# Gate matrix expansion: three of four second-key one-hots built by one comparison, their gates multiplied in on ScalarE

### What does this kernel compute?

```python
sv, si = lax.top_k(sc, PEER_TOPK)
cand = (sv[:, :, 0, :, None] + sv[:, :, 1, None, :]).reshape(t, PEER_HEADS, PEER_TOPK * PEER_TOPK)
cidx = (si[:, :, 0, :, None] * PEER_KEYS + si[:, :, 1, None, :]).reshape(t, PEER_HEADS, PEER_TOPK * PEER_TOPK)
top_v, top_p = lax.top_k(cand, PEER_TOPK)
experts = jnp.take_along_axis(cidx, top_p, axis=-1)
gates = jax.nn.softmax(top_v, axis=-1).astype(h.dtype)
...
act = jax.nn.gelu(jnp.einsum('cd,chkd->chk', xc, u_tab[ec]), approximate=False)
return jnp.einsum('chk,chkd->cd', gc * act, v_tab[ec])
```

### Which lines change?

`ohB` gets four buffers in place of two. For tokens 1 to 3 of a quad VectorE makes one comparison over 3 x 128 columns, which gives ones without gates; token 0 is built as before, comparison and gate in one instruction. ScalarE then multiplies the three one-hots by their gates in place, a scale from `idxT`, and signals `gated_ready`, for which TensorE now waits. ScalarE does this two quads ahead of the copy of a bank. VectorE waits for the quad four earlier to be multiplied on TensorE, where it waited for the one two earlier.

```diff
--- before.py
+++ after.py
@@ -291,7 +291,7 @@
         oh_at = o
         ohA, _ = at("ohA", [4, 4, P], o)
         work, o = at("work", [16, P], o)
-        ohB, _ = at("ohB", [2, 4, P], o)
+        ohB, _ = at("ohB", [4, 4, P], o)
         cand_at = o
         cand, o = at("cand", [8, 256], o)
         pairs, t = at("pairs", [HEADS, PAIRS], cand_at)
@@ -459,6 +459,7 @@
         idxT_full = sem("idxT_full")
         idxT_ready = sem("idxT_ready")
         oh_ready = sem("oh_ready")
+        gated_ready = sem("gated_ready")
         quad_full = sem("quad_full")
         quad_ready = sem("quad_ready")
         tile_expanded = sem("tile_expanded")
@@ -1121,9 +1122,9 @@
                         score_tile(t + (NS + 1))
 
                     def quad(i, u):
-                        pe.wait_ge(oh_ready, l * N_QUAD + t * QUADS + i * 4 + (u + 1))
+                        pe.wait_ge(gated_ready, l * N_QUAD + t * QUADS + i * 4 + (u + 1))
                         for k in range(4):
-                            last = mm(bank(4 + u, k * P, k * P + P), ohA[:, u, k, :], ohB[:, u % 2, k, :],
+                            last = mm(bank(4 + u, k * P, k * P + P), ohA[:, u, k, :], ohB[:, u, k, :],
                                       start=True, stop=True)
                         last.then_inc(quad_full, 1)
 
@@ -1524,11 +1525,35 @@
                             act.wait_ge(g_stored[half], 16 * (l * ND + t))
 
                         st = stg[:, half, :, :, :].rearrange("p b j t -> p (b j) t")
-                        with act.Fori(0, 4) as i:
+
+                        def gate_quad(i, q):
+
+
+                            act.wait_ge(oh_ready, l * N_QUAD + t * QUADS + i * 4 + (q + 1))
+                            for k in range(1, 4):
+                                token = bass.ds(i * 16 + (4 * q + k), 1)
+                                o = ohB[:, q % 4, k, :]
+                                last = A(o, o, ACT.Identity, scale=idxT[:, 2, token])
+                            last.then_inc(gated_ready, 1)
+
+                        def quad_out(i, u):
+
+                            act.wait_ge(quad_full, l * N_QUAD + t * QUADS + i * 4 + (16 * half + u + 1))
+                            nc.scalar.copy(st[:, :, bass.ds(i * 16 + 4 * u, 4)],
+                                           bank(4 + u).rearrange("p (t j) -> p j t", t=4)).then_inc(quad_ready, 1)
+
+                        if half == 0:
+                            gate_quad(0, 0)
+                            gate_quad(0, 1)
+                        with act.Fori(0, 4 - half) as i:
                             for u in range(4):
-                                act.wait_ge(quad_full, l * N_QUAD + t * QUADS + i * 4 + (16 * half + u + 1))
-                                nc.scalar.copy(st[:, :, bass.ds(i * 16 + 4 * u, 4)],
-                                               bank(4 + u).rearrange("p (t j) -> p j t", t=4)).then_inc(quad_ready, 1)
+                                gate_quad(i, 16 * half + u + 2)
+                                quad_out(i, u)
+                        if half:
+                            for u in range(4):
+                                if u < 2:
+                                    gate_quad(3, 16 + u + 2)
+                                quad_out(3, u)
                         act.wait_ge(quad_ready, l * N_QUAD + t * QUADS + 16 * (half + 1))
                         parts = ((0, EARLY), (EARLY, NB)) if final and half == 1 else ((0, NB),)
                         for b0, b1 in parts:
@@ -2128,20 +2153,19 @@
 
                         key = idxT[:, 0, bass.ds(i * 16 + 4 * u, 4)].unsqueeze(2).broadcast_to([P, 4, P])
                         tt(ohA[:, u, :, :], iota.unsqueeze(1).broadcast_to([P, 4, P]), key, ALU.is_equal)
-                        for k in range(4):
-                            token = bass.ds(i * 16 + (4 * u + k), 1)
-                            last = ts_(ohB[:, u % 2, k, :], iota, idxT[:, 1, token], idxT[:, 2, token], ALU.is_equal, ALU.mult)
-                        last.then_inc(oh_ready, 1)
+                        others = idxT[:, 1, bass.ds(i * 16 + (4 * u + 1), 3)].unsqueeze(2).broadcast_to([P, 3, P])
+                        tt(ohB[:, u, 1:4, :], iota.unsqueeze(1).broadcast_to([P, 3, P]), others, ALU.is_equal)
+                        token = bass.ds(i * 16 + 4 * u, 1)
+                        ts_(ohB[:, u, 0, :], iota, idxT[:, 1, token], idxT[:, 2, token], ALU.is_equal, ALU.mult
+                            ).then_inc(oh_ready, 1)
 
                     for u in range(4):
-                        if u >= 2:
-                            dve.wait_ge(quad_full, l * N_QUAD + t * QUADS + (u - 1))
                         onehots(0, u)
                     with dve.Fori(1, P // 16) as i:
                         for u in range(4):
 
 
-                            dve.wait_ge(quad_full, l * N_QUAD + t * QUADS + i * 4 + (u - 1))
+                            dve.wait_ge(quad_full, l * N_QUAD + t * QUADS + i * 4 + (u - 3))
                             onehots(i, u)
                 dve.wait_ge(hhi_ready, l + 1)
                 tt(hT_lo[:, :, D0:T], hT[:, :, D0:T], hT_hi[:, :, :].bitcast(F32), ALU.subtract).then_inc(hlo_ready, 1)
```

### What did one profiled run look like?

How to read it: one execution, slowest core, us unless ns; L and a number is a source line. 1 busy time by engine, 2 the same in 40 slices (tenths; PEclk the granted TensorE clock), 3 DMA queues, 4 the chain that set the end, 5 groups by cost and what they waited for, 6 DMA issues and landing times.

```text
span 4694.8 us, 67028 instructions
## 1 busy us (share of the span) xinstructions
PE 4083.7 (87%) x23702; PEld 3584.3 (76%) x23702; DVE 3542.0 (75%) x6464; ACT 1482.1 (32%) x2065; POOL 2014.6 (43%) x1123
## 2 busy tenths in 40 slices
PE   6889999763799999999888999997448999999996
PEld 5866888753699888988777678887337988889885
DVE  2407447689899999999952263487898999999998
ACT  2226322222333332333232363232223333333331
POOL 1200313000287777877622004120004887778774
PEclk9999999887999999999988999998789999999998
DMA  5220332332699999999853104323228999999996
GB/s 219 108 96 1 135 148 99 131 108 81 223 401 403 383 394 372 408 394 396 329 199 135 51 19 153 130 108 127 84 81 311 403 396 398 393 373 405 389 396 250
DMA packets 334645, 1130.38 MB, mean 241 GB/s; under 512 B 26368, under 2 KB 124720, under 8 KB 277104
## 3 DMA queue, kind: packets, MB, share of 16 engines
q0 software_dynamic: 151168, 552.73, 30.4%
q1 hardware_dynamic: 83312, 519.61, 28.2%
q10 hardware_dynamic: 99968, 55.58, 3.9%
HBM read 1068.30 MB, written 59.51 MB: 240 GB/s over the span
## 4 chain that ended last, share of the span: by engine, by line
DVE 34%; PE 29%; POOL 10%; DVEq 10%; issue 9%; DMA 6%; ACT 2%; ACTq 0%; SPq 0%; POOLq 0%
PE PS L703 8%; DVE acc L2182 6%; DVE ring_lo L2152 5%; POOL got_a L678 5%; POOL got_b L678 5%; PE PS L712 4%; PE PS L713 4%; PE PS L714 4%; DVE ohB L2133 3%; DVEq L2174 3%; DMA ring<-weights 3%; DVE spare L2182 3%; PE PS L707 3%; DVEq L2159 3%; DVE got_b L2179 2%
## 5 line engine op out<-in xcount | busy, mean ns | idle before, releaser
L1509 ACT CAST ring_hi<-ring 128x2048 fp32r<-128x2048 f32 x256 | 489.7, 1913 | 1266.9 <-DMA ring<-weights 1266.9
L678 POOL DMA_INDIRECT got_a<-u_rows,sidx x256 | 426.5, 1666 | 866.0 <-DMA gate_matrix<-stg 768.2
L712 PE MATMUL PS<-hT_hi,ring_hi 128*128 128x384 f32 x2048 | 688.7, 336 | 14.2 <-DVE ring_lo L2152 14.2
L714 PE MATMUL PS<-hT_hi,ring_lo 128*128 128x384 f32 x2048 | 688.3, 336 | 0.0
L713 PE MATMUL PS<-hT_lo,ring_hi 128*128 128x384 f32 x2048 | 687.4, 336 | 0.0
L712 PE MATMUL PS<-ring_hi,W_hi 128*128 128x512 f32 x1536 | 607.5, 396 | 51.3 <-DVE W_lo L2168 51.3
L656 POOL TENSOR_TENSOR ring_lo<-ring,mhi 128x2048 fp32r<-128x2048 f32 x48 | 223.5, 4655 | 902.3 <-ACT mhi L1347 902.3
L713 PE MATMUL PS<-ring_lo,W_hi 128*128 128x512 f32 x1536 | 604.1, 393 | 0.0
L714 PE MATMUL PS<-ring_hi,W_lo 128*128 128x512 f32 x1536 | 604.1, 393 | 0.0
L2152 DVE TENSOR_TENSOR ring_lo<-ring,ring_hi 128x2048 fp32r<-128x2048 f32 x256 | 585.2, 2287 | 0.0
L678 POOL DMA_INDIRECT got_b<-v_rows,sidx x256 | 427.1, 1669 | 160.7 <-DVE acc L2182 90.2
(11 more groups left out here) (365 smaller groups left out, 8497.9 us busy)
## 6 DMA issues: line engine op xcount, KB each, us to landing
ring<-weights SPq DMA_DIRECT2D x444, 1024.0 KB, 7.7
G<-gate_matrix SPq DMA_DIRECT2D x128, 384.0 KB, 9.1
gate_matrix<-stg ACTq DMA_DIRECT2D x10, 4096.0 KB, 15.9
gate_matrix<-stg ACTq DMA_DIRECT2D x2, 3584.0 KB, 18.1
x_wait<-x POOLq DMA_DIRECT2D x2, 2560.0 KB, 23.0
x<-x_wait ACTq DMA_DIRECT2D x10, 512.0 KB, 10.0
lnr<-lnrows POOLq DMA_DIRECT2D x4, 1024.0 KB, 5.1
got_a<-u_rows,sidx POOLq DMA_INDIRECT x256, 9.0
```

The source lines that it names most:

```text
L678: pool.indirect_dma_start(out=got[n % GB], out_offset=None, in_=u_rows[:, :] if phase % 2 == 0 else v_rows[:, :], in_offset=bass.IndirectO ...
L712: mm(out, a_hi, b_hi, start=first, stop=False)
L714: return mm(out, a_lo, b_hi, start=False, stop=final)
L1509: nc.scalar.copy(ring_hi[s][:, :], ring[:, s, :]).then_inc(hi_ready, 1)
```

### What were the times without the change?

| what | us |
|---|---|
| median of 3 runs (4692.81 to 4699.29) | 4697.08 |
| the profiled execution, its own time | 4696.58 |
| span of its trace | 4694.8 |
| VectorE `ohB` L2133 from first to last start | 982.7 to 3552.6 |
| VectorE in 1082 to 1133 (second tile's expansion, 51 us), busy | 49.51 |
| TensorE in the same stretch, busy | 36.63 |
| ScalarE in the same stretch, busy | 17.77 |

### What did the forecast say?

VectorE bounds the quads at 1.63 us before, ScalarE at about 1.47 after. Tiles one and two give about 6.5 us each, tile three loses about 3: 10 us a layer, 20 in all, so 4677 us, range 4646 to 4708.

### What happened to the run time?

Run time went down by 1.1%.

The changed kernel takes 4645.65 us (median of 4, 4644.05 to 4647.86), the kernel before 4698.18 us beside it. The ratio is 0.9891, with a 95% interval of 0.9873 to 0.9908. It is 52.5 us faster, where 20 were forecast, and the time lies just outside the range given. The spans of the two traces, 4694.8 and 4642.2 us, differ by 52.6. The mean granted TensorE clock is 0.944 in both, so the clock does not explain the difference. (In the stretches where experts are picked the clock was lower than given above: 0.53 before from 1037 to 1079 us, and 0.52 after from 1031 to 1069, with TensorE busy for about 1 us.)

The account below looks back on a forecast made before the run.

Parts of the forecast that it names:

- VectorE set the pace, and the change lifts it: Quads before the change: VectorE, without a gap, sets 1.63 us a quad; it would need some 1.32 us after.
- ScalarE becomes the pace setter: Quads after the change: ScalarE at 1.45 to 1.5 us a quad sets the pace, against VectorE's some 1.32.
- ScalarE's price of a quad: ScalarE per quad: 0.59 us copy, overlapping a little, plus three multiplications of 0.28 to 0.32 us: 1.45 to 1.5 us.
- the third tile: Third tile of each layer: loses about 3 us, as ScalarE's casts between its halves, some 6.5 us, add in full.
- 47 + 3 + 6.5 us: Third tile: 32 quads about 47 us at 1.47, some 3 to fill the longer chain, some 6.5 of casts.
- the hand-over between tiles: Ends of tiles one and two: some 5 us of maxima now hidden, ScalarE ends the tile; about 6.5 us gained each.

### Why was the prediction right on the pace setters and wrong in its size?

**The main cause of the outcome.** Two things add up to the 52.5 us. The larger is the move of work: with four `ohB` buffers already there, one merged comparison and three multiplications on ScalarE took the kernel from 4681.3 to 4645.7 us, 36 us, since a quad's pace fell from VectorE's 1.63 us to ScalarE's 1.36. On 192 quads that pace is worth 52 us, and some 16 of them were lost again in the third tiles, where ScalarE's casts now stop TensorE: such a tile took 54.1 us with the buffers alone and 53.3 with the change. The smaller is the deeper buffering: with the two extra `ohB` buffers alone the kernel took 4681.3 us against 4700.2, 19 us less, at an unchanged pace. No run has the move of work with two buffers, so what it is worth without them stays open.

**Right: VectorE set the pace, and the change lifts it.** The forecast read from the gapless VectorE row that a quad costs 1.63 us and that VectorE would need 1.32 after. The trace of after shows 1.32, and with the multiplications on ScalarE left out a quad took 1.33 us.

**Right: ScalarE becomes the pace setter.** With a fourth multiplication on ScalarE the kernel took 4699.3 us, as slow as before, though VectorE did less. Its lead in the changed kernel is smaller than the forecast 0.15 us a quad: 1.35 us against VectorE's 1.33. VectorE runs ahead at its own pace and stops for a buffer only in the third tile's pause (four waits, 13.9 us in the kernel); elsewhere the lag is paid at the end of the tile.

**Wrong: ScalarE's price of a quad, 1.45 to 1.5 us.** This is the step that failed. It measured 1.36. The three multiplications were priced well (0.28 to 0.32 us each forecast, 0.30 measured). The copy was not: the forecast took its printed 0.59 us and allowed for only "a little" overlap, and from its start to the next instruction's it takes 0.46. The trace of before held the answer: after the pause of the third tile, four copies in a row take 2.04 us there, so (2.04 - 0.59) / 3 = 0.48 us from one to the next. The forecast of 1.47 in place of 1.36 is 0.11 us on 192 quads, 21 of the 31 us between the forecast 4677 and the measured 4645.7.

The Trainium skill has the same in "Perfetto Trace Analysis", section "Optimizing Scalar/DVE Operations": profiled latency holds a part that overlaps with the next instruction. By "ScalarE: Activation LUTs", section "What ACT_TABLE_LOAD costs", an activation with immediate scale and bias takes 186 ns plus 0.833 ns an element, each pointer operand adds 93, and neighbours overlap by about 93. With the scale as the one pointer operand that makes 386 and then 293 ns, an estimate by that page; this case's trace agrees, with 384 ns as the shortest duration of a multiplication (the median is 410) and 0.30 us from start to start.

**Missed: what the two extra buffers do by themselves.** The forecast counted four `ohB` buffers only as the means to run ahead of ScalarE. They took away a gap of 2.24 us that VectorE had between a tile's last one-hot and the first maximum, and a wait of 0.5 to 1.5 us for a free `ohB` buffer ahead of each tile's third quad. They also kept VectorE from stopping for ScalarE's three casts between the halves of the third tile, where it had lost 1.8 us. With the two extra buffers alone, the first two tiles of a layer were 3.1 and 3.8 us shorter and the third 2.5, some 9 us a layer.

**Wrong in sign: the third tile.** The forecast let it lose 3 us a layer, and it gained 3.3 (56.6 to 53.3). That the casts would add in full was right: ScalarE's 6.4 us of casts stopped TensorE for 7.0 us, and with the multiplications left out, tile three took 45.3 us. But the quads were cheaper than forecast (0.11 x 32 = 3.5 us). And the forecast's own terms, 47 + 3 + 6.5 us with a loss of 3, put the tile before at 53.5 us, where it took 56.6.

**Right in kind, wrong in size: the hand-over between tiles.** The forecast let a tile end with ScalarE, after 50 us in place of 57, with VectorE's maxima hidden in that time. So it is: VectorE is done with the maxima first and waits 2.0 us for ScalarE. But from a tile's first one-hot to the work behind the maxima it took 48.0 us, where the kernel before took 58.7 and 59.4: the quads were cheaper, though filling and emptying the chain took some 4.5 us in place of 3, and the forecast's 57 counted 5 us of maxima, where a gap of 2.2 and 3.3 us of maxima stand, and no wait for a buffer. So tiles one and two won 10.7 and 11.5 us, where 6.5 were forecast.

### What carries over to other kernels?

Price a chain of small instructions on one engine by the distance from start to start, taken from a place where that engine ran without a gap. Printed durations overlap, on ScalarE here by 0.1 us or more for each instruction, and taking one of them nearly in full hid 21 us of the win. When work moves between two engines, work out both paces for each split: of those measured here, three of four was the best, and the fourth multiplication gave back all. Then look for what else stands in the queue of the engine that takes the work: here its casts cost some 16 us that the paces do not show. Last, ask of each buffer added "for the change" what it does without the change; here it was about a third of the gain.

### What did the runs show of the hardware that was not expected?

With two `ohB` buffers VectorE stood 2.24 us at "issue" between its last one-hot of a tile and the first maximum of the next tile, which stands at the start of the next pass of its loop over the tiles. With four buffers, the same instructions and the same pace, it did not stand at all. The only difference is that the wait ahead of each quad asks for a result two quads older, so it is met long before VectorE gets there.

The traces also hold the packets of a queue that the profile names "instruction", which fetches code; one of 0.01 MB stands at this place. The line of that queue in the DMA view, for the kernel before from 1035.16 to 1035.70 us, and for the one with four buffers alone from 1034.5 to 1035.1:

```profile
q14 instruction: 1, 0.01, 5.9%
...
q14 instruction: 1, 0.01, 4.2%
```

In the kernel before, the packet starts at 1035.17 us, 0.1 us after VectorE's last one-hot has ended, and the maxima start 2.1 us after it; at the other three such places it is 2.0 to 2.1 us, with gaps of 2.06 to 2.15. With two gates on ScalarE it is 2.0 us at all four places, but the packet starts while VectorE still has 1.5 to 1.8 us of one-hots to do, and gaps of 0.27 to 0.51 us are left. With four buffers alone it starts 2.4 us before the maxima, at all four, and no gap is left. In the changed kernel there is neither a packet ahead of the maxima nor a gap.

So the maxima come no sooner than 2.0 us after the fetch begins, and VectorE stands idle for what its own work does not cover. This ties the gap to the fetching of code. That VectorE's sequencer works ahead of the engine when its waits are met early, and so starts the fetch sooner, fits these traces but is an inference: they do not say for which engine a packet was, and no run measured the sequencer by itself. The Trainium skill, "Runtime: NRT & Kernel Launch", section "Instruction fetch mechanics", says that a taken branch to code outside the fetched window stalls until that code is fetched. These traces agree, with the 2.0 to 2.4 us from packet to maxima.
